# A dense fp32 transformer kernel on one core: earlier input of the dilated attention, its values of two groups as seven block products, and earlier starts of two projections

## The diff under test

The values of groups 1 and 2 of a head become a fourth slot of seven block products, with the tokens as the stationary side; the values of group 0 stay plain products, with weights in a place of their own. The weight sums of the slots use two buffers in turn, not three. The input of the dilated attention is written by ScalarE without the scale of the norm, six of the eight tiles before the last gates; the scale enters the tables of the rotation (`DC`, `DS`) and, per token, the values (`RC`), and its sum of squares is taken within the first slot. The last two tiles of the gated embedding are handled in four quarters, in both layers. Two output projections start with the features that are ready, ahead of the last head's products. In `norm` of the two first feed-forward layers the differences and sums of the input follow all its tiles.

```diff
@@ -640,39 +641,33 @@
...
             def dil_head(h, first):
                 _, base, _, _ = STRASSEN["dil"]
-                for u in range(6):
-                    def wait(sl):
-                        if u < 2 and first:
-                            strassen_done("ple0")(sl)
-                        elif u < 2:
-
-                            sp.wait_ge(buf_full[1], b + 2 * h - (1 - u))
-                        elif u < 5:
-
-                            sp.wait_ge(s.u_m, 7 * (base + 3 * h + u - 2) + 4)
+                v = w.rearrange("(k p) n -> p k n", p=P)
+                for g in range(4):
+                    if first and g < 2:
+                        strassen_done("ple0")(g)
+                    else:
+                        sp.wait_ge(s.u_m, 7 * (base + 4 * h + g - 2) + 4)
+                    fill_pair(w, g % 2, [g * D + h * P, (3 + g) * D + h * P] if g < 3 else
+                              [7 * D + h * P, 8 * D + h * P])
+                    if g == 1:
+                        if first:
+                            sp.wait_ge(s.u_m, 7 * base)
                         else:
-
-                            sp.wait_ge(buf_full[0], b + 2 * h + 1)
-                    dil_fill(u, h, wait)
+                            for q in range(2):
+                                sp.wait_ge(buf_full[q], b + h)
+                        for j in range(2):
+                            load(m["WV0"][:, 4 * j:4 * j + 4, :], v[:, 4 * j:4 * j + 4, ds(6 * D + h * P, P)], s.v0_in)
 
...
@@ -710,7 +705,19 @@
                                   stop=(j == len(pairs) - 1))
                 last.then_inc(buf_full[par], 1)
 
-            def cols_phase(name, iters, width, src=H, norm_of=None, conv=False):
+            def begun(name, n, k0, k1, width):
+
+                if k0 == 0:
+                    pe.wait_ge(ring_full[0], 32 * (FILLS[name] + 1))
+                    pe.wait_ge(buf_free[n], BUFS[name])
+                for k in range(k0, k1):
+                    for u, v in parts(width):
+                        last = mm(psl[:, n, u:v], WC[0][:, k, n * P:(n + 1) * P], O[:, k, u:v], start=(k == 0),
+                                  stop=(k == KD - 1))
+                if k1 == KD:
+                    last.then_inc(buf_full[n], 1)
...
+            def cols_phase(name, iters, width, src=H, norm_of=None, conv=False, ahead=0):
...
                             head = first and sl == n == 0
+                            if first and sl == 0 and n < ahead:
+                                begun(name, n, KD - 1, KD, width)
+                                continue
...
@@ -1200,10 +1210,14 @@
...
             pe.wait_ge(s.r_u_out, 12 * H_EVEN)
+            pe.wait_ge(s.r_state, 12 * H_EVEN)
+            pe.wait_ge(s.r_o, 12 * H_EVEN)
+            pe.wait_ge(s.o_new, 2 * H_EVEN - 1)
+            begun("even_out", 0, 0, 2, T)
             delta_out_sums(H_EVEN - 1, whole(psc))
-
+            begun("even_out", 0, 2, KD - 1, T)
             pe.wait_ge(s.o_new, 2 * H_EVEN)
-            cols_phase("even_out", 2, T, O)
+            cols_phase("even_out", 2, T, O, ahead=1)
             square_sum("ffn0", T)
...
@@ -1399,11 +1412,17 @@
...
-                    n, e = base + 3 * h + g, ev + 3 * h + g
-                    raw, ws, first = WC[g % 2], weights[g], before is None and g == 0
+                    n, e = base + 4 * h + g, ev + 4 * h + g
+                    raw, ws, first = WC[g % 2], weights[g % 2], before is None and g == 0
...
                     def four(out, lhs, rhs, ready):
 
+                        if g == 3:
+                            for t in range(2):
+                                c = slice(t * P, (t + 1) * P)
+                                last = steps(out[:, c], [(rhs[:, j, c], lhs[:, j, :]) for j in range(4)])
+                            last.then_inc(s.u_m, 1)
+                            return
                         for j in range(4):
                             if first and ready is None:
                                 pe.wait_ge(s.h_new, H_COUNT["mix3"] - KD + 2 * j + 2)
...
-                    if before is not None and g:
+                    if before is not None and g in (1, 2):
                         dil_values(before, 2 * g - 1)
                     if before is not None and g < 2:
                         dil_turn(before, 2 * g)
                     four(m2, ws["sum"][:, :, P:2 * P], B11, None)
                     if first:
                         raw_products()
+                        square_sum("mix3", LAT)
...
+                    if first:
+                        pe.wait_ge(s.l_rs, 1)
+                        for t in range(NRES):
+                            last = mm(psd[:, t:t + 1], m["RSP"][:, t * P:(t + 1) * P], ident[:, 0:1], start=True, stop=True)
+                        last.then_inc(s.l_rs, 1)
                     return e
...
+                def v_tiles(par):
+                    for t in (2 * par, 2 * par + 1):
                         tok = slice(t * P, (t + 1) * P)
-                        last = steps(psl[:, par, tok], [(H[:, k, tok], WC[u % 2][:, k, 0:P]) for k in range(KD)])
+                        last = steps(psl[:, par, tok], [(H[:, k, tok], m["WV0"][:, k, :]) for k in range(KD)])
                     last.then_inc(buf_full[par], 1)
...
-                slot(1)
-                e = slot(2)
+                for g in range(4):
+                    e = slot(g)
+                pe.wait_ge(s.v0_in, 32 * (h + 1))
                 pe.wait_ge(s.u_copy, 2 * e + 2)
-                v_tiles(3, 0, 0, range(4))
-                pe.wait_ge(s.u_out, 2 * e + 2)
-                v_tiles(4, 1, 0, range(4))
-                v_tiles(5, 0, 1, range(2))
+                v_tiles(0)
                 pe.wait_ge(s.l_rope, 6 * h + 6)
                 if before is not None:
                     pe.wait_ge(s.l_o, h)
                 dil_scores(h, 0)
-                v_tiles(5, 1, 1, range(2, 4))
+                pe.wait_ge(s.u_free, 3 * e + 3)
+                v_tiles(1)
+                pe.wait_ge(s.u_out, 2 * e + 2)
                 for i in range(1, 4):
                     dil_scores(h, i)
 
             dil_head(0, None)
             with pe.Fori(1, 8) as h:
                 dil_head(h, h - 1)
+            pe.wait_ge(s.l_o, 7)
+            begun("dil_out", 0, 0, KD - 1, LAT)
             for i in range(4):
                 dil_turn(7, i)
+                if i == 3:
+                    begun("dil_out", 1, 0, KD - 1, LAT)
                 dil_values(7, i)
...
             pe.wait_ge(s.l_o, 8)
-            cols_phase("dil_out", 2, LAT, O)
+            cols_phase("dil_out", 2, LAT, O, ahead=2)
             mlp(1)
...
+                def gate(piece, t, x, y):
+                    act.wait_ge(s.ple_rs, GATE_PIECES * l + piece + 1)
+                    fn(m["GT"][:, t, x:y], m["GT"][:, t, x:y], ACT.Sigmoid).then_inc(s.ple_gate, 1)
+
+                def dil_input(k):
+                    act.wait_ge(s.x_ple, k + 1)
+                    fn(tiles(H[:, k, 0:LAT]), by_residue(X[:, k, 0:LAT]), ACT.Identity,
+                       scale=m["v_norm_mix_2"][:, KD + k:KD + k + 1]).then_inc(s.h_new, 1)
...
+                    if u == KD // 2 - 1:
+                        for p, (t, x, y) in enumerate(((0, LAT // 2, LAT), (1, 0, LAT // 2), (0, 0, LAT // 2),
+                                                       (1, LAT // 2, LAT))):
+                            if l == 0 and p == 2:
+                                act.wait_ge(s.u_m, made(STRASSEN[ple][1] + u, 2))
+                                for k in range(KD - 2):
+                                    dil_input(k)
+                            gate(2 * u + p, t, x, y)
+                    else:
+                        for c in (2 * u, 2 * u + 1):
+                            gate(c, c % 2, 0, LAT)
...
                 strassen(ple, LAT, gates, loop=False)
                 for c in (KD - 2, KD - 1):
+                    if l == 0:
+                        dil_input(c)
                     square_of(after, LAT, c)
...
+                n, e = base + 4 * h + g, ev + 4 * h + g
                 act.wait_ge(s.u_free, 3 * e - 1)
...
             def dil_head(h, before):
-                for g in range(3):
+                for g in range(4):
...
+                if before is None:
+                    act.wait_ge(s.l_rs, 3)
+                act.wait_ge(buf_full[0], b + h + 1)
+                for t in range(2):
+                    c = slice(t * P, (t + 1) * P)
+                    last = fn(m["DV"][:, 0, c], psl[:, 0, c], ACT.Identity, scale=m["RC"][:, t:t + 1])
+                last.then_inc(buf_free[0], 1)
...
                 n = NORMS.index(name)
                 if strassen is not None:
                     weight_sums(strassen, 0, 0)
-                    weight_sums(strassen, 0, 1)
                 dve.wait_ge(s.n_rs, n + 1)
                 for k in range(KD):
                     for q, (u, v) in enumerate(parts(width)):
```

(145 more changed lines are left out.)

23 lines of the change are left out of this document (removed).

## The program it belongs to

```python
def second_block(x, p, positions, ...):
    h = x
    for i in range(DEPTH):                       # DEPTH = 2: i=0 short convolution, i=1 dilated attention
        hn = rmsnorm(h, norm_mix[i])
        mixed = short_conv_mixer(hn, ...) if i == 0 else dilated_attention_mixer(hn, positions, w_qkv, w_o)
        h = h + mixed
        h = h + squared_relu_mlp(rmsnorm(h, norm_mlp[i]), mlp_w_up[i], mlp_w_down[i])
        ple_gate = jax.nn.sigmoid(rmsnorm(h, norm_ple[i]) @ ple_w_gate[i])
        h = h + ple_gate * (p[i] @ ple_w_proj[i])
    return rmsnorm(h, norm_final)

def dilated_attention_mixer(h, positions, w_qkv, w_o):   # 3 groups of 8 heads of 128
    qkv = (h @ w_qkv).reshape(b_, s_, 3, g_ * hh, dh)    # w_qkv: 1024 x 9216
    q = partial_rotary(qkv[:, :, 0], positions)
    k = partial_rotary(qkv[:, :, 1], positions)
    v = qkv[:, :, 2]
    for g, (window, dilation) in enumerate(((128, 1), (512, 4), (2048, 16))):
        o_g, lse_g = dilated_window_attention(q[:, :, g], k[:, :, g], v[:, :, g], window, dilation)
    o = sum(softmax(lse over g)[..., None] * o_g)
    return o.reshape(b_, s_, hh * dh) @ w_o
```

## Baseline

| | before |
|---|---|
| time of 3 runs, us | 4280.0, 4280.03, 4283.89 (median 4280.03) |
| profiled execution, us | 4280.43 |
| its span, us | 4278.6 |
| TensorE matmul busy | 4074.5 us (95%) |
| VectorE, ScalarE, GpSimd busy | 2085.4, 813.7, 787.8 us |
| granted TensorE clock, mean | 0.98 |
| chain that ended last | PE 88%, DVE 6%, ACT 2%, issue 2%, DMA 1% |

### Profiler output for the unedited kernel

One profiled execution on the slowest core, in us unless ns is written; L12 is line 12 of the kernel. 1 busy time (PEld: TensorE's weight loads), 2 busy tenths in 40 slices (PEclk: granted clock), 3 DMA queues, 4 the chain that ended last, 5 costly groups with the idle time before them and its releaser, 6 DMA issues.

```text
span 4278.6 us, 48437 instructions
## 1 busy us (share of the span) xinstructions
PE 4074.5 (95%) x18496; PEld 3043.8 (71%) x18496; DVE 2085.4 (49%) x3595; ACT 813.7 (19%) x1339; POOL 787.8 (18%) x672
## 2 busy tenths in 40 slices
PE   8999988898999999999899999999989999999998
PEld 4455577864555555555788886888868989768886
DVE  1133256624444631442556575654566565545545
ACT  2233344412110002552110010000111111110002
POOL 0037744510000300000002000220023131111200
PEclk9999999999999999999999999999989999999999
DMA  4234300001222113111232232222212222222221
GB/s 169 100 135 148 108 21 1 31 20 50 59 59 59 54 64 74 30 30 49 79 88 76 91 82 79 85 93 95 80 53 70 59 69 59 64 79 88 94 89 59
DMA packets 390735, 309.47 MB, mean 72 GB/s; under 512 B 24016, under 2 KB 360272, under 8 KB 390480
## 3 DMA queue, kind: packets, MB, share of 16 engines
q1 hardware_dynamic: 390608, 307.73, 23.3%
HBM read 305.60 MB, written 2.10 MB: 72 GB/s over the span
## 4 chain that ended last, share of the span: by engine, by line
PE 88%; DVE 6%; ACT 2%; issue 2%; DMA 1%; POOL 0%; SPq 0%; DVEq 0%; POOLq 0%; ACTq 0%
PE ps_lin L819 17%; PE ps_lin L709 12%; PE ps_lin L756 9%; PE ps_d L819 8%; PE ps_lin L1412 5%; PE ps_lin L692 5%; PE ps_d L756 4%; PE ps_c L819 4%; PE ps_d L692 3%; PE ps_lin L928 2%; PE ps_c L756 2%; PE ps_d L1226 2%; PE ps_lin L1138 2%; PE ps_c L692 2%; PE ps_lin L1117 1%
## 5 line engine op out<-in xcount | busy, mean ns | idle before, releaser
L709 PE MATMUL ps_lin<-mixed,ring 128*128 128x512 f32 (+1 forms) x640 | 251.4, 555 | 7.2 <-DVE mixed L2418 5.3
L709 PE MATMUL ps_lin<-hid_in,ring 128*128 128x512 f32 (+1 forms) x768 | 254.2, 490 | 3.9 <-ACT hid_in L1592 3.2
L819 PE MATMUL ps_lin<-hid_in,mixed 128*128 128x384 f32 (+1 forms) x704 | 206.2, 446 | 25.3 <-ACT hid_in L1592 25.3
L819 PE MATMUL ps_lin<-arena,ring 128*128 128x256 f32 (+1 forms) x832 | 226.2, 425 | 1.1 <-DVE arena L2082 1.1
L709 PEld LDWEIGHTS ps_lin<-hid_in,ring 128*128 128x128 f32 x768 | 146.7, 192 | 112.2 <-issue 101.5
L709 PEld LDWEIGHTS ps_lin<-mixed,ring 128*128 128x128 f32 x640 | 122.8, 192 | 134.9 <-issue 121.9
L2919 POOL TENSOR_TENSOR hid_in<-arena 128x256 f32<-128x256 f32 (+1 forms) x60 | 50.1, 864 | 891.8 <-PE ps_d L819 891.8
L756 PE MATMUL ps_lin<-arena,ring 128*128 128x256 f32 (+1 forms) x864 | 214.1, 401 | 0.0
L819 PEld LDWEIGHTS ps_lin<-arena,ring 128*128 128x128 f32 x832 | 157.9, 190 | 64.3 <-issue 3.8
L2106 DVE TENSOR_TENSOR arena<-ring 128x1024 f32<-128x1024 f32 x84 | 119.5, 1423 | 171.2 <-PE ps_d L756 139.9
L2786 POOL TENSOR_TENSOR rstd<-rstd,square 128x512 f32<-128x512 f32 (+1 forms) x50 | 75.6, 1512 | 690.6 <-ACT square L1576 689.7
(11 more groups left out here) (462 smaller groups left out, 7833.0 us busy)
## 6 DMA issues: line engine op xcount, KB each, us to landing
ring<-in_ffn_w_in SPq DMA_DIRECT2D x88, 512.0 KB, 4.6
resid<-in_ada_w SPq DMA_DIRECT2D x20, 2048.0 KB, 7.8
ring<-in_mlp_w_up SPq DMA_DIRECT2D x64, 512.0 KB, 4.5
ring<-in_mlp_w_down SPq DMA_DIRECT2D x64, 512.0 KB, 4.4
ring<-in_attn_w_qkv SPq DMA_DIRECT2D x48, 512.0 KB, 4.9
ring<-in_ffn_w_out SPq DMA_DIRECT2D x32, 512.0 KB, 4.4
ring<-in_even_w_in SPq DMA_DIRECT2D x28, 512.0 KB, 4.8
ring<-in_sc_w_in SPq DMA_DIRECT2D x24, 512.0 KB, 4.7
```

The costliest lines, as they stand in the source:

```text
L709: last = mm(psl[:, par, u:v], lhs, rhs[:, u:v], start=(j == 0), stop=(j == len(pairs) - 1))
L819: last = mm(out, lhs[:, j, :], rhs[:, j, :], start=(j == 0), stop=(j == 3))
```

## A guess before measuring

TensorE was taken to bound the kernel (95% busy, 88% of the last-ending chain). Savings of 14.5, 20, about 10, 5 and perhaps 1.5 us summed to 51 us, giving 4229 us, between 4216 and 4248.

## Measured

Faster: a run takes 1.6% less time than it did.

The changed kernel takes 4214.35 us (median of 4 runs, 4213.14 to 4216.24), the kernel before beside it 4281.96 us (4 runs, 4280.0 to 4286.28): a ratio of 0.9841, with a 95% interval of 0.9824 to 0.9858. The profiled executions took 4280.43 us before and 4216.24 us after, with spans of 4278.6 and 4214.4 us.

A forecast was written before the change was run, and what follows sets the result against it.

The forecast's parts named there:

- early projections: Output projections begun early: cover waits of 4.4 us (last head's softmax) and 5.3 us (first network), together about 10 us.
- The start of the dilated attention: From embedding's end to full-rate first products: unscaled input from ScalarE leaves 6 to 7 us idle, 20 us less.
- moved sums in the norm: Two first feed-forward layers: sums put behind the tiles return a fifth of 25.3 us of input waits, 5 us.
- The path: Whole kernel: TensorE bounds it, 95% busy, 88% of last-ending chain; removing matmuls and filling its idle time pays.
- The values as block products: Value products of each head: 176 records instead of 192, 1.8 us off a head, 14.5 us over eight heads.
- The way to the other side: Two weight buffers delay weight sums; 32 slots each wait 3 us, 96 us lost, about 4325 us; slower given 0.03.

## Looking back

### Why the prediction was right about the direction and too small in the amount

The main cause of the 67.6 us is idle time of TensorE that is gone. In the stretches that the change touches, 67.5 us shorter in the traces, TensorE stands idle for 42.0 us less (34.7 us less over the whole span, as idle time elsewhere varies from run to run). Another 14.3 us are matmuls that are no longer done: doing one block product twice in each head, which puts the number of value matmuls back, cost 14.3 us. The other 11 us are products that run faster, mostly since less of the work runs at half clock behind a wait. Of these 67.5 us, runs that put one thing back show 43.7: 16.9 for the early projections, 12.5 for the order in the norm and 14.3 for the matmuls. The start of the dilated attention, 14.8 us, was not undone by itself and is read from the traces.

The step that failed is the size of the waits. The prediction counted 9.7 us for the two early projections, where the traces differ by 18.7 us; 5 us for the moved sums in the norm, where 12.5 us were measured; and nothing for the waits ahead of the other heads' transposes, where 5.3 us went. At the start of the dilated attention it counted 20 us, where 14.8 us were measured. In all it had 22.2 us too little in some places and 5.4 us too much in others; that the total is no further off is luck.

**The path: right.** The prediction said that TensorE sets the end (95% busy, 88% of the chain that ended last) and that what counts is matmuls taken away and idle time filled. After the change the heads' stretch has 534.6 us of matmuls in 534.6 us.

**The values as block products: right, also in size.** 16 matmul records fewer a head at 0.113 us were to give 14.5 us over eight heads. The records put back cost 14.3 us.

**The early projections: the step that failed worst.** They were sized by the listed waits alone, 5.3 and 4.4 us, 9.7 us together. Undoing both brought back 8.8 and 8.1 us, and between the traces of before and after the two stretches differ by 10.5 and 8.2 us. Two things were left out. There was a second wait in each place, 2.0 us in the first and 1.3 us in the second. And such a wait cost more than its length, since TensorE came back from it at half clock. Windows of the kernel before, around its wait for the last output of the first mixer, with the granted clock behind POOL's busy time:

```profile
893.00:897.00 4.00, 0.00 (x0) 0.00 (x0) 1.18 (x2) 2.72 (x4) 0.00 (x0) 0.50 0.00 0
...
897.00:901.00 4.00, 3.15 (x5) 1.85 (x6) 0.80 (x1) 0.00 (x0) 0.00 (x0) 0.50 0.00 0
901.00:905.00 4.00, 4.00 (x9) 2.07 (x8) 0.00 (x0) 0.00 (x0) 0.00 (x0) 0.62 0.00 0
905.00:909.00 4.00, 4.00 (x14) 2.37 (x13) 0.00 (x0) 0.00 (x0) 0.00 (x0) 1.00 0.00 0
```

TensorE does nothing from 893 to 897 us, and then runs the projection's first 12 records from 897.85 to 904.90 us, in 7.05 us (a record that crosses the edge of a window is counted in both). After the change 24 records of the same kind take 7.74 us, so 12 take 3.87 us at full clock; that is 3.2 us more. The sum of squares ahead of the longer wait took 2.49 us, almost all at half clock, where it takes 1.45 us after the change, 1.0 us more. The waits themselves, 2.0 and 5.35 us, have shrunk to one of 1.2 us, by 6.2 us. Together that is 10.4 of the 10.5 us. The page's busy share counts these slow records as busy time, so a sum of waits never shows them. The Trainium skill, "TensorE: Matmul & The Clock Gate", section Part 1, says that the gate passes half of the pulses to an array that has been idle and all of them to a busy one; the trace agrees, 0.50 in the idle window and behind it, 1.00 from 905 us on, and after the change 1.00 in the same work.

The second place, behind the last head, in the kernel before:

```profile
3724.21 1.51 PE L1384 MATMUL ps_c<-const,arena 128*128 128x128 f32 x6 [4.44 <-DVE arena L2741]
3727.05 2.93 PE L692 MATMUL ps_d<-arena 128*128 128x128 f32 x12 [1.33 <-ACT arena L1997]
```

Both waits are gone, 5.8 us. The other 2.4 of the 8.2 us are the transposes and products behind them, at a granted clock of 0.51 from 3724.2 to 3730.5 us: the same twelve value products take 1.60 us after the change, not 2.93 us.

**The moved sums in the norm: right in direction, 5 us where 12.5 were measured.** The prediction held that a fifth of the 25.3 us of waiting would return "since the work is only put behind the tiles". With the old order alone put back, the two layers lost 12.5 us. VectorE's timeline of the kernel before shows why, in the first layer:

```profile
989.56 1.23 DVE L2106 TENSOR_TENSOR mixed<-ring 128x1024 f32<-128x1024 f32 x1 [1.69 <-DMA ring<-in_ffn_w_in]
...
992.51 3.26 DVE L2066 SCALAR_TENSOR_TENSOR hid_in<-resid,small,rstd 128x512 f32<-128x512 f32 x6
995.89 0.56 DVE L2082 TENSOR_TENSOR arena<-hid_in 128x384 f32<-128x384 f32 x1
996.37 0.55 DVE L2083 TENSOR_TENSOR arena<-hid_in 128x384 f32<-128x384 f32 x1
996.84 2.20 DVE L2066 SCALAR_TENSOR_TENSOR hid_in<-resid,small,rstd 128x512 f32<-128x512 f32 x4
```

The norm's scale was ready at 990.5 us, but VectorE was waiting for the second slot's weights and then summing them, until 992.5 us; and each pair of tiles then waited for about 1 us of differences that TensorE did not need yet. After the change it is one piece, with nothing between, and the differences are done while TensorE works on the first products:

```profile
983.54 8.55 DVE L2114 SCALAR_TENSOR_TENSOR hid_in<-resid,small,rstd 128x512 f32<-128x512 f32 x16 [2.68 <-ACT rstd L1610]
```

**The rest of the heads: missed, 5.3 us.** The prediction named the 4.4 us that TensorE waited behind the last head, but not the 3.9 us that it waited ahead of the first transpose of the other seven. Those are gone too, and with each about 0.2 us of restart, as a head's slots take 44.97 us before, where 0.50 us of wait is listed, and 44.26 us after. Before, the next head's weights came late, since the ring was full of value weights, and GpSimd's sums of them ran against the softmax on VectorE. The rows of the kernel before:

```profile
3291.02 2.25 DVE L2749 TENSOR_SCALAR arena<-arena,small 128x768 f32<-128x768 f32 x1
...
3290.50 2.35 POOL L2928 TENSOR_TENSOR arena<-ring 128x1024 f32<-128x1024 f32 x1 [2.68 <-DMA ring<-in_attn_w_qkv]
```

A scaling that takes 0.62 us alone took 2.25 us there. With the ring free earlier the sums are over before the softmax starts. Holding them back in the changed kernel slowed one scaling a head to 1.56 us and cost 2.3 us in the heads. So 2.3 of the 5.3 us are shown; that the other 3 us are the same collision at its full former size, and the restarts, is read from the traces and was not tried by itself. The Trainium skill, "SBUF — State Buffer", section "Who interferes with whom", says that a VectorE operation in a two-port mode, which `tensor_scalar` can enter, and a GpSimd operation block each other; the trace agrees, 2.25 us against 0.62.

**The start of the dilated attention: 14.8 us where 20 were predicted.** That the input no longer waits for the sum of squares was right. The 6 to 7 us of idle time that were to remain were near: 7.6 us remain. What failed here is the 20 us. They are the whole 27.2 us from the end of the embedding to 3152.18 us, less the idle time that remains; but TensorE was idle for only 19.9 of the 27.2 us, in five waits. Four of them, in the kernel before (the fifth, 1.52 us, is ahead of 3152.18 us):

```profile
3130.72 2.05 PE L882 MATMUL ps_c<-rstd,const 128*128 128x512 f32 x2 [5.77 <-POOL rstd L2786]
...
3141.96 1.19 PE L1412 MATMUL ps_lin<-hid_in,arena 128*128 128x256 f32 x2 [7.49 <-DVE hid_in L2688]
3146.70 1.22 PE L1412 MATMUL ps_lin<-hid_in,arena 128*128 128x256 f32 x2 [3.55 <-DVE hid_in L2688]
3149.44 1.22 PE L1412 MATMUL ps_lin<-hid_in,arena 128*128 128x256 f32 x2 [1.52 <-DVE hid_in L2688]
```

The rest were products that are still done after the change. So the idle time fell by 12.3 us, and 2.5 us came from products that run faster. Nor was TensorE at full rate from 3152.18 us on, as the prediction read it: the ten records there took 4.63 us, at a granted clock of 0.51 up to 3157 us.

What remains was not what I expected either. After the change TensorE waits 5.2 us for GpSimd's first weight sums and 2.3 us for the input, and these sums slow VectorE's last gates; yet with the sums left out the stretch took 25.7 us and not 25.8. The limit is ScalarE, which writes the input in the order of residues, six tiles ahead of the last two gates and two behind them, at 1.13 to 1.2 us a tile. Written in the order of the tokens, and without the sums, a tile took 0.63 us and the stretch 22.4 us. The prediction left out the time of these tiles. The listed releaser, GpSimd, was not what set the end.

**The way to the other side** (two weight buffers, each of 32 slots waiting 3 us) did not come up: no slot of the heads waits for weight sums after the first. Its four sums were also put too high, at 8.4 us or more a slot: GpSimd is busy for 219.1 us over 30 slots of the heads, 7.3 us each.

### What to carry to other kernels

Size a wait of TensorE by the stretch from the last product ahead of it to the first at full clock behind it, not by the listed idle time: here taking 6.2 us of waits away gained 10.5 us. On an engine that feeds TensorE, work that is not needed yet belongs behind the last tile that is, even where it looks like filler: 12.5 us came from moving it. And where a releaser ends a wait, look whether a second chain ends at the same time before counting on its removal: taking GpSimd's sums away removed a wait of 5.2 us and gained 0.1 us.

### What the runs showed of the hardware that I had not expected

- TensorE at half clock behind a wait: 12 records in 7.05 us against 3.87 us, with a granted clock of 0.50 and 0.62 in the two windows behind the wait.
- ScalarE takes 1.13 us for a 128x512 tile that it reads with a stride of four elements, and 0.63 us for the same tile read in order.
- A VectorE product or sum of two 128x256 operands takes 0.41 us alone and 1.4 to 1.9 us beside GpSimd's weight sums, as the timelines of the changed kernel and of the one without these sums show:

```profile
3104.55 1.92 DVE L2658 TENSOR_TENSOR arena<-arena 128x256 f32<-128x256 f32 x1
```

```profile
3101.18 0.41 DVE L2658 TENSOR_TENSOR arena<-arena 128x256 f32<-128x256 f32 x1
```
